# Ten of the gate sums of the modulation taken between the blocks, in place of products that nobody reads

## The edit

Ten of the twelve gate sums leave the ticks and slots (the two that `lay0` takes for itself at its start stay). A new `gate_sum(j, bank)` makes the same two products in the gap at the block's end: after `lay0` and `lay1` in banks 2 and 3 once x of the first half is updated, between `na` and `ffn` in banks 1 and 3, between `ffn` and `mla` in banks 2 and 3, and for `mla`'s own two parts in banks 6 and 7 while the latent vectors are normed. 20 products of constants go from these places. ACT copies the two banks behind the next block's `h_hi` (`gates_out`), and the DMA of the bias row (`get_brow`) stands behind that. `acc` must now hold both gate parts until the block's end; in `ffn`, where parts 6 to 9 follow in `acc`, parts 4 and 5 get a buffer `acc_far`. DVE's order of work is the same but for that buffer's name.

```diff
-LAY_ADA = {1: 0, 4: 1, 9: 2, 10: 3, 12: 4, 15: 5}
+LAY_ADA = {1: 0, 4: 1, 9: 2, 10: 3}
-NA_ADA = {1: 2, 4: 3, 6: 4, 10: 5}
+NA_ADA = {1: 2, 4: 3}
-MLA_ADA = {8: 10, 9: 11}
-FFN_ADA = {**{s: (s - 1,) for s in range(1, 7)}, 7: (6, 7), 8: (8,), 9: (9,)}
+FFN_ADA = {1: (0,), 2: (1,), 3: (2,), 4: (3,), 7: (6, 7), 8: (8,), 9: (9,)}
...
+        def acc_of(phase, j):
+            return acc_far[:, j - 4, :] if phase == "ffn" and j in (4, 5) else acc[:, j % 2, :]
...
+            def gate_sum(j, bank):
...
+                if j % 6 == 4:
+                    pe.wait_ge(*e.at("brow", 1, 16))
+                t.matmul(PS[:, bank, :], ones[:], acc_of(e.phase, j), start=True, stop=False)
+                c = (j % 6 - 4) * 512
+                t.matmul(PS[:, bank, :], ones[0:1, :], brow[0:1, c:c + 512], start=False,
+                         stop=True).then_inc(*e.inc("gate_sum"))
...
                 if l == 1:
-                    turn(xn_l, first=4)
+                    turn(xn_l)
                 keep_warm(2, 0)
                 feat_slot(0, LAY_BANK[0:2], fresh=True)
+                if l == 1:
+                    pe.wait_ge(*e.at("gates", 0))
                 feat_slot(2, LAY_BANK[2:4])
...
                 out_moba(0)
                 out_moba(1)
+                pe.wait_ge(*e.at("x", 1))
+                for c in range(2):
+                    gate_sum(unit + 4 + c, PS_OUT[0] + c)
...
                 for s in range(FFN_SLOTS):
+                    if s == 1:
+                        pe.wait_ge(*e.at("gates", 0))
                     feat_slot(ffn_up(s), (gbank(2 * s), gbank(2 * s + 1)), (0, 2, 1, 3), fresh=s == 0)
...
-            turn(xn_f, second=4, bank=0)
+            def na_gates():
+                e.resume("na")
+                gate_sum(4, 1)
+                pe.wait_ge(*e.at("x", 2))
+                gate_sum(5, 3)
+                e.resume("ffn")
+
+            turn(xn_f, between=na_gates)
...
-                keep_warm(5, 0)
+                e.resume("ffn")
+                for c in range(2):
+                    gate_sum(4 + c, 2 + c)
+                e.resume("mla")
+                keep_warm(1, 0)
                 turn(xn_m, 2)
...
                 for m in range(MT):
-                    keep_warm(1 + m, 2)
+                    if m == 0:
+                        keep_warm(1, 6)
+                    else:
+                        gate_sum(10, 6)
                     pe.wait_ge(*e.at("cn", m + 1))
...
-                keep_warm(3, 2)
+                gate_sum(11, 7)
+                pe.wait_ge(*e.at("gates", 0))
+                keep_warm(1, 2)
...
+            def gates_out(buf, banks):
+                for c, b in enumerate(banks):
+                    act.wait_ge(*e.at("gate_sum", c + 1))
+                    ins = a.activation(gate[buf][:, c * 512:(c + 1) * 512], PS[:, b, :], ACT.Copy)
+                ins.then_inc(*e.inc("gates"))
...
                     if s >= 1:
-                        if s == 7:
-                            get_brow(5)
                         for j in FFN_ADA.get(s, ()):
                             ada_out(j, 1 if j < 6 else 2)
...
-                            if q >= 2:
+                            if ph in ("lay1", "na", "ffn") and q < 2:
+                                dve.wait_ge(*e.at("gate_sum", 0))
```

More of the change, by code:

```diff
@@ L246 @@
     "act_turned": {"moe": 7, "more": 7},
-    "ada_sum": {"pre": 4, "lay0": 8, "lay1": 6, "na": 6, "ffn": 10, "mla": 2},
-    "bank0": {"lay": 5, "na": 3, "ffn": 8, "mla": 3},
+    "ada_sum": {"pre": 4, "lay0": 6, "lay1": 4, "na": 4, "ffn": 8},
+    "bank0": {"lay": 5, "na": 3, "ffn": 7, "mla": 3},
     "bank1": {"lay": 4, "na": 3, "ffn": 7, "mla": 3},
-    "bank2": {"lay": 4, "na": 3, "ffn": 7, "mla": 3},
-    "bank3": {"pre": 4, "lay0": 8, "lay1": 6, "na": 6, "ffn": 10, "mla": 5},
+    "bank2": {"lay": 4, "na": 3, "ffn": 8, "mla": 3},
+    "bank3": {"pre": 4, "lay0": 6, "lay1": 4, "na": 4, "ffn": 8, "mla": 3},
     "bank4": {"mla": 1},
@@ L255 @@
     "bank7": {"lay": 1, "na": 1, "mla": 1},
-    "brow": {"pre": 1, "lay": 1, "na": 1, "ffn": 2},
+    "brow": {"pre": 1, "lay": 1, "na": 1, "ffn": 1, "mla": 1},
     "c": {"mla": 2},
@@ L287 @@
     "g_tanh": {"lay": 1},
+    "gate_sum": {"lay": 2, "na": 2, "ffn": 2, "mla": 2},
+    "gates": {"lay": 1, "na": 1, "ffn": 1, "mla": 1},
     "gg": {"lay": 1},
@@ L589, in build @@
         mv = take("mv", [P, MT, D])
+        acc_far = nc.alloc_sbuf_tensor_at("acc_far", [P, 2, 512], F32, offset=pos[0])
         mo = take("mo", [P, MT, 512])
@@ L994, in ada @@
                     if j % 6 == 4:
-                        pe.wait_ge(*e.at("brow", 0 if e.phase == "mla" else j // 6 + (e.phase != "lay0"), 16))
+                        pe.wait_ge(*e.at("brow", 0, 16))
                     t.matmul(PS[:, 3, :], ones[:], a, start=True, stop=False)
@@ L999, in ada, with turn @@
                 last.then_inc(*e.inc("ada_sum"))
-            def turn(src, banks_free=4, first=0, second=0, bank=0):
+            def turn(src, banks_free=4, between=None):
                 def part(b, m):
@@ L1014, in turn @@
                     part(b, 0)
-                keep_warm(second, bank)
+                if between is not None:
+                    between()
                 pe.wait_ge(*e.at("xn", 2))
@@ L1810, in ada_out @@
             def ada_out(j, buf):
-                act.wait_ge(*e.at("ada_sum", (j - 10 if e.phase == "mla" else PARTS[e.phase].index(j)) + 1))
+                q = PARTS[e.phase].index(j)
+                act.wait_ge(*e.at("ada_sum", q - 1 if e.phase == "ffn" and j > 5 else q + 1))
                 j6 = j % 6
@@ L1968, in layer @@
                     act.dma_start(gpost[:], dram["gpost"][1]).then_inc(*e.inc("gpost", 16))
+                h_hi()
+                if l == 1:
+                    e.resume("lay0")
+                    gates_out(1, (PS_OUT[0], PS_OUT[0] + 1))
+                    e.resume("lay1")
                     get_brow(2)
-                h_hi()
                 def scaled_q(s, dst, table):
@@ L2203, in _ @@
             squares_on(xn_f)
+            h_hi()
+            e.resume("na")
+            gates_out(0, (1, 3))
+            e.resume("ffn")
             get_brow(4)
-            h_hi()
             ffn()
@@ L2216, in latent @@
                 h_hi()
+                e.resume("ffn")
+                gates_out(1, (2, 3))
+                e.resume("mla")
+                get_brow(5)
                 for m in range(MT):
@@ L2379, in raw_to @@
                         dve.wait_ge(*e.at(f"raw_in{r}", sum(q == r for q in RAW_AT[ph][:i + 1]), 16))
-                        dst = acc[:, j % 2, :]
+                        dst = acc_of(ph, j)
                         if kh == 0:
                             q = PARTS[ph].index(j)
-                            if q >= 2:
+                            if ph in ("lay1", "na", "ffn") and q < 2:
+                                dve.wait_ge(*e.at("gate_sum", 0))
+                            elif ph == "ffn" and j > 5:
+                                dve.wait_ge(*e.at("ada_sum", j - 3))
+                            elif q >= 2 and not (ph == "ffn" and j > 3):
                                 dve.wait_ge(*e.at("ada_sum", q - 1))
```

35 lines of the change are left out of this document (16 added, 19 removed).

## The program it belongs to

```python
# first_block, two layers
cs = jax.nn.silu(c)
mod = cs @ w_ada[l] + b_ada[l]
shift, scale, gate = mod[:, None, :D], mod[:, None, D:2 * D], mod[:, None, 2 * D:]
h = rmsnorm(x, g_pre[l]) * (1.0 + scale) + shift
y = hybrid_mixer(h, w_in[l], w_out[l], ...)
x = x + gate * rmsnorm(y, g_post[l])
...
# second_block, two layers, each with two blocks
mod = c_act @ w_ada[i] + b_ada[i]
sh_a, sc_a, g_a, sh_f, sc_f, g_f = jnp.split(mod, 6, axis=-1)
h = _modulate(x, sh_a, sc_a)
m = attention(h)                 # neighbourhood (i = 0), latent (i = 1)
x = x + g_a[:, None, :] * m
h = _modulate(x, sh_f, sc_f)
f = ffn(h)                       # swiglu (i = 0), experts (i = 1)
x = x + g_f[:, None, :] * f
```

## Where the time went without the edit

| | |
|---|---|
| timed runs | 1502.3, 1507.58, 1511.05 us; median 1507.58 |
| span of the profiled execution | 1502.1 us (no other time of this execution is given; the lowest run is 0.2 us above it, the median 5.5 us) |
| busy share of the span | TensorE (PE) 93%, VectorE (DVE) 81%, ScalarE (ACT) 58%, GpSimd (POOL) 7% |
| chain that ended last | PE 68%, DVE 20%, ACT 6%, DMA 3% |
| gate sums (two products each) | 12 in the program, 24 instructions on each of L996 and L998 |
| products that nobody reads (L922) | 84 instructions, 43.4 us |

### Profiler output for the unedited kernel

The page is one execution under the profiler, slowest core; times in us unless marked ns, Lnnn a source line. Parts: engine busy times, 40 slices in busy tenths (PEclk is TensorE's granted clock), DMA queues, the critical chain, the costliest instruction groups (busy, mean ns, idle before and its releaser), DMA issues.

```text
span 1502.1 us, 20639 instructions
## 1 busy us (share of the span) xinstructions
PE 1400.8 (93%) x7712; PEld 1168.4 (78%) x7712; DVE 1212.8 (81%) x1479; ACT 866.9 (58%) x1222; POOL 109.4 (7%) x115
## 2 busy tenths in 40 slices
PE   3999999999999999999998999999999999999992
PEld 2878778887788767998886787888888888888781
DVE  7989658696686547999877537999999999999895
ACT  2535545455454445433335636788787788787771
POOL 1000000000010000000001005011011010010101
PEclk9999999999999999999999999999999999999996
DMA  9946525375255624777784118999999999997872
GB/s 394 361 179 271 227 97 192 154 280 225 104 219 227 225 96 169 284 298 300 299 343 150 57 34 346 354 394 373 380 387 373 387 377 383 395 373 305 327 288 98
DMA packets 61551, 402.75 MB, mean 268 GB/s; under 512 B 6534, under 2 KB 9734, under 8 KB 15116
## 3 DMA queue, kind: packets, MB, share of 16 engines
q1 hardware_dynamic: 52560, 379.45, 64.7%
q10 hardware_dynamic: 7020, 15.17, 2.8%
q0 software_dynamic: 1872, 6.82, 1.3%
HBM read 392.49 MB, written 8.91 MB: 267 GB/s over the span
## 4 chain that ended last, share of the span: by engine, by line
PE 68%; DVE 20%; ACT 6%; DMA 3%; issue 2%; POOL 1%; DVEq 0%; ACTq 0%; POOLq 0%; SPq 0%
PE PS L910 18%; PE PS L912 18%; PE PS L911 18%; DVE w_lo L2374 8%; DVE acc L2392 3%; DMA raw<-in_ws 2%; ACT w_hi L1747 1%; PE PS L1085 1%; PE PS L1105 1%; PE PS L1405 1%; PE PS L1094 1%; PE PS L991 1%; PE PS L922 1%; PE PS L1035 1%; PE PS L998 1%
## 5 line engine op out<-in xcount | busy, mean ns | idle before, releaser
L2374 DVE TENSOR_TENSOR w_lo<-raw,w_hi 128x2048 fp32r<-128x2048 f32 x231 | 534.4, 2314 | 42.4 <-ACT w_hi L1747 33.1
L1747 ACT ACTIVATE w_hi<-raw 128x2048 fp32r<-128x2048 f32 x231 | 438.3, 1916 | 128.1 <-DMA raw<-in_ws 82.8
L910 PE MATMUL PS<-w_hi,h_hi 128*128 128x512 f32 (+2 forms) x812 | 330.2, 407 | 7.6 <-DVE w_lo L2374 2.7
L912 PE MATMUL PS<-w_hi,h_lo 128*128 128x512 f32 (+2 forms) x812 | 315.9, 389 | 0.0
L911 PE MATMUL PS<-w_lo,h_hi 128*128 128x512 f32 (+2 forms) x684 | 265.2, 388 | 0.0
L910 PE MATMUL PS<-h_hi,w_hi 128*128 128x256 f32 x776 | 228.0, 294 | 4.3 <-DVE h_lo L2433 1.3
L911 PE MATMUL PS<-h_lo,w_hi 128*128 128x256 f32 x776 | 219.6, 283 | 0.0
L912 PE MATMUL PS<-h_hi,w_lo 128*128 128x256 f32 x776 | 219.6, 283 | 0.0
L2392 DVE SCALAR_TENSOR_TENSOR acc<-raw,cs,acc 128x512 f32<-128x512 f32 x252 | 189.5, 752 | 8.9
L910 PEld LDWEIGHTS PS<-w_hi,h_hi 128*128 128x128 f32 x812 | 153.8, 189 | 49.9 <-issue 8.5
L912 PEld LDWEIGHTS PS<-w_hi,h_lo 128*128 128x128 f32 x812 | 153.7, 189 | 32.1
(11 more groups left out here) (342 smaller groups left out, 1877.0 us busy)
## 6 DMA issues: line engine op xcount, KB each, us to landing
raw<-in_ws SPq DMA_DIRECT2D x303, 1024.0 KB, 6.1
raw_rows<-in_ws SPq DMA_DIRECT2D x28, 1024.0 KB, 5.9
raw_gates<-in_ws SPq DMA_DIRECT2D x28, 1024.0 KB, 6.2
y_rows<-ysb ACTq DMA_DIRECT2D x10, 512.0 KB, 7.2
rp<-in_rp ACTq DMA_DIRECT2D x8, 384.0 KB, 5.0
ckb<-in_ck ACTq DMA_DIRECT2D x2, 1024.0 KB, 7.7
y_rows<-ones ACTq DMA_DIRECT2D x3, 512.0 KB, 5.1
x<-in_x SPq DMA_DIRECT2D x1, 1024.0 KB, 13.1
```

The lines of the kernel that those rows point to most:

```text
L910: t.matmul(out, lhs[0], rhs[0], start=start, stop=False, skip_group_check=True)
L912: return t.matmul(out, lhs[1], rhs[0], start=False, stop=stop, skip_group_check=True)
L1747: a.activation(wh[:, SPL_AT[e.phase][i], :], raws[r], ACT.Copy).then_inc(*e.inc("hi"))
L2374: v.tensor_tensor(wls[r], raws[r], wh[:, s, :].bitcast(F32), ALU.subtract).then_inc(*e.inc("raw_used"))
```

## Measured

Run time went down by 1.1%.

The changed kernel takes 1490.49 us (median of six runs, 1488.65 to 1492.89); the kernel before, timed beside it, takes 1507.26 (six runs, 1502.3 to 1511.05). The ratio is 0.989, with an interval of 0.9876 to 0.9904: faster by 1.1%, 16.8 us. The prediction said 1493 and 14.5 us.

What follows compares the result with a forecast made beforehand. PE was taken to set the pace in most places, DVE where its list is late. Terms 9.0 + 2.4 − 1.05 + 4.1 = 14.45 us, taken off the median 1507.6, gave 1493; range 1486 to 1500.

Steps and rivals of the forecast that it cites:

- the likeliest case: Whole kernel: the forecast of 1493 us from the summed terms, given a chance of 0.50.
- Layers, 9.0: `lay0` and `lay1`, two sums each: 2.4 us from the first, 2.1 from the second, 4.5 per layer.
- DVE's wait near 176: Sign in `lay0`: DVE's wait for PE's logits, 6.23 us before, was to stay about as long.
- the rival that DVE holds the layers: Layers: DVE is next late, the lead is lost in tick 12; gain 3.95 us, time 1503.6; chance 0.20.
- `na`, 2.4: `na`, two sums: 4.4 us gained at the first, less a longer slow stretch at tick 10 and a late start.
- 0.25 for the late start: `na`, tick 10: 0.25 us taken off the gain, beside 1.75 for the slow stretch behind the wait.
- `ffn`, −1.05: `ffn`, two sums: slot 7's wait grows to about 6 us; 0.7 gained, 1.75 lost to a longer slow stretch.
- `mla`, 4.1, bounds 3.0 to 4.3: `mla`: two sums of 2.1 us and 0.1 for gate copies, less at most 0.2 at the start.
- Both sums stand in the chain: `mla`, 857 to 882: PE fully busy and both sums in the chain, so both count, 2 × 2.1 = 4.2 us.
- The gaps, nothing: Block ends: ten sums replace 20 products of constants at no cost, covered by the norm's chain.
- Slower, by falls at the block ends: Rival: clock falls at five block ends, 3.4 us lost each, 17 against 14.45, time 1510; chance 0.06.

Runs made afterwards that it cites:

- e5: Kernel before with only the layers' four sums moved; `na`, `ffn` and `mla` keep theirs at their ticks and slots: 1502.51 us, ratio 0.9953.
- e8: Kernel before, none of its sums moved, with the second part of `ffn`'s slot 7 in a bank of its own: 1502.43 us, ratio 0.9965.
- e6: Changed kernel with five products of constants in each of two PE waits, `ffn` slot 7 and `na` tick 10: 1489.61 us, ratio 0.9874.
- e3: Changed kernel with the second part of `ffn`'s slot 7 summed into a bank of its own: 1484.94 us, ratio 0.9854.
- e1: Changed kernel with `mla`'s two gate sums back at ticks 8 and 9 and constants at its start as before: 1494.0 us, ratio 0.991.
- e4: Changed kernel with each of the ten sums in the gaps replaced by two products of constants, so gates are wrong: 1491.12 us, ratio 0.9891.
- e10: Changed kernel, profiled again without an edit: 1490.63 us, span 1488.7.
- e7: Changed kernel with slot 7's second part in its own bank and five products of constants in `na`'s tick 10 wait: 1482.75 us, ratio 0.9827.
- e9: Kernel before, profiled again without an edit: 1506.16 us, span 1504.1.

## Afterwards

### Why the prediction held, and where it failed

The time (1493 against 1490.5) and the likeliest case were right. By its steps:

- **Layers, 9.0:** measured 3.8 and 4.1, 7.9. The mechanism was right: held by DVE at the end of a head, then free. The size was off by 0.7 and 0.4, and all of it is the first sum: PE kept 1.7 and 2.0 us of it where the prediction had 2.4, as DVE's list gained only 0.6 us up to L2811 and PE waits for it. The second sum gave 2.1, in full as said. DVE's wait near 176 was to stay about as long and fell from 6.23 to 3.03. e5 rejects the rival that DVE holds the layers.
- **`na`, 2.4:** measured 4.1 and, between the second profiles, 5.0; with these sums in their ticks `na` took 159.3, 160.5, 163.0 (e8) and 163.2 (e5), with them moved and no other change in `na` 155.1 to 155.4, so the gain is 4 to 8 us, from one execution to another. No run moves `na`'s sums alone. Each step is in the trace: 4.8 gained at `nao` (4.4 said), the wait grown to 5.14 (about 5 said), the slow stretch doubled. The mis-sized term is the price of that doubling, 1.75 us with 0.25 for the late start, together 2.0, which was 0.75: a part of the stretch still lies in the wait (5.49 of 6.80 us busy). e6 gives 0.6 for the whole stretch.
- **`ffn`, −1.05:** measured −0.3. DVE let 0.6 us through (0.7 said), the wait grew to 5.85 (about 6 said), the slow stretch doubled to 6.8. The price of the doubling was 0.9 (the lead of DVE's `hb` falls from 15.1 in slot 7 to 14.2 in slot 8), not 1.75; here too a part of the stretch still lies in the wait (4.84 of 6.80 us busy). e8 and e3 show that the wait swallowed the sums.
- **`mla`, 4.1, bounds 3.0 to 4.3:** the step that failed. "Both sums stand in the chain" was true, and still only one of them was worth its time: e1 gives 2.2 for the ticks and 1.8 with the start, below the lower bound. PE busy for 25.00 of 25.00 doesn't say that what PE does next could have begun earlier. The two rows of ACT and PE at 861.77 and 862.51 would have told it. At the block's start 0.8 us were lost (14.23 to 13.42 of lead), where +0.2 was allowed for: 0.4 in the first transposes, in a slow stretch at 778 to 781, and 0.4 behind them, where the sums are (e1: 0.37). And behind the block the routing lost another 1.6 us, from a lead of 15.5 to 13.9, with a slow stretch at 935 to 938 that the kernel before doesn't have there in either profile. e3, which has neither of these two slow stretches and the same program there, loses neither the first 0.4 nor the 1.6.
- **The gaps, nothing:** right at the four block ends, where the lead is kept. e4 with constants in the sums' place has the same time.
- **Slower, by falls at the block ends:** three of the block ends in the changed kernel have a slow stretch behind them (225, 406 and 778), where the kernel before has one in its first profile and none in its second. They are 3.4 us long (the first 6.8 in e10), and the lead fell by 0.3 us at the first and 0.4 at the third. They cost far less than the 3.4 us each that the rival took.
- **What the terms don't hold:** 1.4 us of lead at the first sum of `lay0` (a start that came 1.0 earlier, where the profiles vary from 22.5 to 23.6, and 0.4 more), and 1.6 in `lay1` from a slow stretch at 287 to 291 that the changed kernel doesn't have in either profile (e7, with the same layers as the changed kernel, has one at 285). Terms as measured: 7.9 + 4.1 − 0.3 − 0.4 (`mla` with routing) + 1.4 + 1.6 − 0.3 (first end) = 14.0, the 14.1 between the profiles. Each timed execution is 2.0 us longer than its span (1489.97 and 1488.0; 1506.16 and 1504.1), so the first profile of before was of an execution 3 us below the median. The 2.7 us more between the medians are of the size of the slow stretches by which the kernel before varies (e9, and `na` in e8); which ones, the timed runs don't say.

So the sum came out near by luck in good part: the layers (1.1) and `mla` (4.5) gave less than said, `na` (1.7) and `ffn` (0.7) more, and 2.7 us that no term holds (1.4 + 1.6 − 0.3), among them the start and a slow stretch that e7 has too, made up for most of the rest.

The rule of the Trainium skill that the prediction weighed ("TensorE: Matmul & The Clock Gate", section "HAM oscillation — how this bites in real kernels": waits between bursts let the clock fall) agrees with the trace: 0.54 at each of the two longer waits, 1.00 with products in them (e6). By e6's profile it cost 2.6 and 0.6 us.

### What to carry to other kernels

Before an instruction on a full engine is counted as gain, look up when all that the next ones wait for, inputs and a free bank, was ready: an engine without idle time can still be just in time for it, and the removed work then turns into a wait. Where PE gains ahead of a point at which two products share a bank through another engine's copy, the gain goes into that wait, with a slow stretch behind it; give the second product another bank (here worth 8.5 us of `ffn` in the profile, and 5.5 by the medians, on top of the change). Work that must run sometime, but not at a given place, can take the place of filling products in the gap of a norm's chain.

### What the runs showed of the hardware

- A wait can cost more than its length: at the 5.85 us in slot 7 the granted clock was 0.54 for 6.8 us, a part of them still in the wait, and products that nobody reads, put into the wait, were worth 2.6 us.
- The same program has its slow stretches at other places in another execution: the kernel before has one at 286 or 287 in both profiles, but in the second (e9) one at 340.6 as well, which cost 1.6 us of lead, and one at 460 in place of one at 417, which cost 1.2.
- A stretch at half clock costs nearly half of its length where PE is busy throughout (1.6 us for the 3.4 at 340.6), and less where PE waits for others in it: 0.75 us for 3.4 more in `na`, and 0.3 for 3.4 behind `lay0`.
